# Token ranks by three matmuls with block sums on VectorE, the first expert round outside the branch, and the embedding product split around the token numbers

**Trace summary.** The page is one execution under the profiler, slowest core; times in us unless marked ns, Lnnn a source line. Parts: engine busy times, 40 slices in busy tenths (PEclk is TensorE's granted clock), DMA queues, the critical chain, the costliest instruction groups (busy, mean ns, idle before and its releaser), DMA issues.

```text
span 2325.6 us, 29968 instructions
## 1 busy us (share of the span) xinstructions
PE 2143.8 (92%) x10980; PEld 1755.2 (75%) x10981; DVE 795.0 (34%) x1532; ACT 714.0 (31%) x1137; POOL 549.0 (24%) x257
## 2 busy tenths in 40 slices
PE   5999899997999999869998999978999999999857
PEld 3765467876888887657664678758999999999845
DVE  7453631255220324573536312551101111111044
ACT  4433443334542332443334433331000000000034
POOL 1322123442444444223221234411000000000011
PEclk8999999998999999989999999978999999999978
DMA  4311113332332332222211133226899989999721
GB/s 106 82 46 53 37 46 82 91 90 73 93 107 84 95 111 78 64 51 80 55 43 37 46 82 97 83 91 171 234 262 248 248 238 246 263 235 245 192 83 63
DMA packets 513134, 275.02 MB, mean 118 GB/s; under 512 B 22294, under 2 KB 505110, under 8 KB 513058
## 3 DMA queue, kind: packets, MB, share of 16 engines
q1 hardware_dynamic: 508770, 259.30, 41.3%
q0 software_dynamic: 4288, 14.71, 2.0%
HBM read 264.51 MB, written 9.44 MB: 118 GB/s over the span
## 4 chain that ended last, share of the span: by engine, by line
PE 81%; DVE 7%; issue 5%; ACT 4%; DMA 1%; POOL 1%; DVEq 0%; ACTq 0%; POOLq 0%; SPq 0%
PE ps L1183 25%; PE ps L822 15%; PE ps L823 15%; PE ps L824 15%; PE ps L897 3%; PE ps L872 3%; PE ps L884 2%; DVE rstd L1878 1%; POOL w_lo L720 1%; DVE tmp L2348 1%; ACT w_hi L1407 1%; DVE tmp L1894 1%; DMA x_tok<-in_x_dram 0%; DVE rstd L1874 0%; PE ps L961 0%
## 5 line engine op out<-in xcount | busy, mean ns | idle before, releaser
L720 POOL TENSOR_TENSOR w_lo<-w_raw,w_hi 128x1024 fp32r<-128x1024 f32 (+3 forms) x211 | 515.3, 2443 | 1141.8 <-ACT w_hi L1407 1141.8
L822 PE MATMUL ps<-h_hi,w_hi 128*128 128x512 f32 x1240 | 516.0, 416 | 68.2 <-DVE h_lo L1888 36.0
L823 PE MATMUL ps<-h_lo,w_hi 128*128 128x512 f32 x1240 | 491.4, 396 | 0.0
L824 PE MATMUL ps<-h_hi,w_lo 128*128 128x512 f32 x1240 | 491.3, 396 | 0.0
L1407 ACT ACTIVATE w_hi<-w_raw 128x1024 fp32r<-128x1024 f32 (+1 forms) x211 | 242.4, 1150 | 585.9 <-PE ps L824 585.7
L822 PEld LDWEIGHTS ps<-h_hi,w_hi 128*128 128x128 f32 x1240 | 239.4, 193 | 136.3 <-issue 66.7
L1183 PE MATMUL ps<-hg,ring_a 128*128 128x160 f32 x2048 | 287.1, 301 | 0.9 <-DVE hg L2272 0.9
L1183 PEld LDWEIGHTS ps<-hg,ring_a 128*128 128x128 f32 x2048 | 282.5, 191 | 1.1 <-issue 1.0
L824 PEld LDWEIGHTS ps<-h_hi,w_lo 128*128 128x128 f32 x1240 | 237.7, 192 | 51.8
L823 PEld LDWEIGHTS ps<-h_lo,w_hi 128*128 128x128 f32 x1240 | 238.8, 193 | 49.5 <-issue 5.7
L2254 DVE TENSOR_TENSOR ga<-silu,ps 128x160 f32<-128x160 f32 x88 | 28.3, 321 | 356.8 <-PE ps L1183 356.8
(11 more groups left out here) (268 smaller groups left out, 2629.4 us busy)
## 6 DMA issues: line engine op xcount, KB each, us to landing
w_raw<-in_w_in_dram SPq DMA_DIRECT2D x92, 512.0 KB, 3.7
ring_a<-in_w_exp_gate_dram SPq DMA_DIRECT2D x64, 512.0 KB, 4.9
ring_a<-in_w_exp_up_dram SPq DMA_DIRECT2D x64, 512.0 KB, 4.8
ring_b<-in_w_exp_down_dram SPq DMA_DIRECT2D x32, 704.0 KB, 6.3
ring_a<-in_w_exp_down_dram SPq DMA_DIRECT2D x32, 704.0 KB, 7.9
ring_b<-in_w_exp_gate_dram SPq DMA_DIRECT2D x24, 512.0 KB, 5.8
ring_b<-in_w_exp_up_dram SPq DMA_DIRECT2D x24, 512.0 KB, 5.6
w_raw<-in_w_ffn_gate_dram SPq DMA_DIRECT2D x22, 512.0 KB, 3.8
```

Source lines behind the costliest of these rows:

```text
L720: nc.gpsimd.tensor_tensor(w_lo[:, s, 0:n * width], w_raw[:, s, 0:n * width], w_hi[:, s, 0:n * width].bitcast(F32), ALU.subtract).then_inc( ...
L822: nc.tensor.matmul(dst, wh, hi[:, k, :], start=(first and i == 0), stop=False)
L823: nc.tensor.matmul(dst, wh, lo[:, k, :], start=False, stop=False)
L824: matmul = nc.tensor.matmul(dst, wl, hi[:, k, :], start=False, stop=(last and i == n - 1))
```

**Timings so far.**

| what | us |
|---|---|
| median of 3 runs | 2332.05 (2329.6 to 2334.99) |
| the profiled execution's own time | 2327.59 |
| its span | 2325.6 |
| TensorE busy | 2143.8 (92%) |
| VectorE busy | 795.0 (34%) |
| ScalarE busy | 714.0 (31%) |
| GpSimd busy | 549.0 (24%) |
| share of the chain that ended last | TensorE 81%, VectorE 7%, issue 5%, ScalarE 4% |

**Computes.**

```python
h = rmsnorm(x, ffn_norm[i])
logits = (h @ w_router).astype(jnp.float32)          # [512, 8]
top_val, top_idx = lax.top_k(logits, 2)
top_w = jax.nn.softmax(top_val, axis=-1)
for e in range(8):                                   # D_FF_EXPERT = 1408
    y = y + combine[..., e:e + 1] * swiglu(h, w_gate[e], w_up[e], w_down[e])
x = x + y
g = jax.nn.sigmoid(rmsnorm(x, ple_norm[i]) @ w_ple_gate[i])
x = x + g * (p[i] @ w_ple_proj[i])                   # the embedding product: 256 -> 1024
```

**Patch.**

- The ranks: VectorE first makes running sums of the mask over the token blocks (`earlier`: zero, then four additions, one after another). TensorE then needs three matmuls (4 blocks times 8 experts = 32 columns at once) in place of fourteen of 8 columns.
- The first round of the experts stands outside the loop and the branch on every engine; the loop and the branch remain for rounds 2 to 4, with a second copy of the code.
- `embed(1)` and the wait for all eight evictions stand behind `pick_tokens` of expert 0, and ahead of that of experts 1 to 7. The embedding's PSUM banks are others, so that banks 4 and 5 stay free.

```diff
-PP_BANKS = ((0, 1, 2, 3, 4, 5, 6, 0), (4, 7, 0, 1, 2, 3, 4, 7))
+PP_BANKS = ((0, 1, 2, 3, 4, 5, 6, 0), (7, 0, 1, 2, 3, 6, 7, 0))
...
# SyncE (ScalarE and VectorE in the same way; GpSimd leaves out the branch of round 0)
-                    with turns(sp, ROUNDS, {e_loads: EXPERTS * EXPERT_UNITS}) as r:
-                        with sp.If(sp.value_load(tops[0:1, bass.ds(r, 1)]) > 0):
...
+                    all_experts()
+                    with turns(sp, ROUNDS - 1, {e_loads: EXPERTS * EXPERT_UNITS}) as r:
+                        with sp.If(sp.value_load(tops[0:1, bass.ds(r + 1, 1)]) > 0):
+                            all_experts()
...
# TensorE
-                def pick_tokens():
+                def pick_tokens(e0, e1):
 
-                    for e in range(EXPERTS):
+                    for e in range(e0, e1):
...
-                    t.idx_ready.add(2)
+                    t.idx_ready.add()
...
                     pe.wait_ge(mask_ready, t.mask_ready.next())
-                    for b in range(TB):
-                        for before_b in range(b + 1):
-                            lhs = const[:, K_BEFORE:K_BEFORE + P] if before_b == b else ones
-                            nc.tensor.matmul(ps[:, 5, b * EXPERTS:(b + 1) * EXPERTS], lhs, route[:, 3, before_b, :],
-                                             start=(before_b == 0), stop=(before_b == b))
-                    for b in range(TB):
-                        last = nc.tensor.matmul(ps[:, 5, TB * EXPERTS:(TB + 1) * EXPERTS], ones, route[:, 3, b, :],
-                                                start=(b == 0), stop=(b == TB - 1))
+                    nc.tensor.matmul(ps[:, 5, 0:TB * EXPERTS], const[:, K_BEFORE:K_BEFORE + P], route[:, 3].rearrange("p b e -> p (b e)"),
+                                     start=True, stop=False)
+                    nc.tensor.matmul(ps[:, 5, 0:TB * EXPERTS], ones, earlier[:, 0:TB * EXPERTS], start=False, stop=True)
+                    last = nc.tensor.matmul(ps[:, 5, TB * EXPERTS:(TB + 1) * EXPERTS], ones, earlier[:, TB * EXPERTS:(TB + 1) * EXPERTS], start=True, stop=True)
                     last.then_inc(rank_done, t.rank_done.inc())
-                    embed(0), embed(1)
+                    embed(0)
                     pe.wait_ge(tops_ready, t.tops_ready.next())
-                    pe.wait_ge(pp_ready, t.pp_ready.next(KC))
...
-                        with pe.If(pe.value_load(tops[0:1, bass.ds(r, 1)]) > 0):
-                            pick_tokens()
-                            turn_rows()
-                            gathered_expert(first=True)
...
+                    def all_experts(first_round=False):
+                        pick_tokens(0, 1)
+                        if first_round:
+                            embed(1)
+                            pe.wait_ge(pp_ready, t.pp_ready.next(KC))
+                        pick_tokens(1, EXPERTS)
+                        turn_rows()
+                        gathered_expert(first=True)
...
+                    all_experts(first_round=True)
+                    with turns(pe, ROUNDS - 1, {c: EXPERTS * n for c, n in per_expert.items()} | {t.sel_ready: EXPERTS, t.idx_done: EXPERTS, t.idx_ready: 2,
...
# VectorE
-                V.tensor_tensor(route[:, 3], route[:, 4], route[:, 7], ALU.add).then_inc(mask_ready, t.mask_ready.inc())
+                V.tensor_tensor(route[:, 3], route[:, 4], route[:, 7], ALU.add).then_inc(dve_step, t.dve_step.inc())
+                V.memset(earlier[:, 0:EXPERTS], 0.0).then_inc(dve_step, t.dve_step.inc())
+                for b in range(TB):
+                    dve.wait_ge(dve_step, t.dve_step.now())
+                    add = V.tensor_tensor(earlier[:, (b + 1) * EXPERTS:(b + 2) * EXPERTS], earlier[:, b * EXPERTS:(b + 1) * EXPERTS], r(3, b), ALU.add)
+                    if b < TB - 1:
+                        add.then_inc(dve_step, t.dve_step.inc())
+                add.then_inc(mask_ready, t.mask_ready.inc())
```

More of the change, by code:

```diff
@@ L1 @@
-from contextlib import ExitStack, contextmanager
+from contextlib import ExitStack, contextmanager, nullcontext
 import numpy as np
@@ L380, in build_trunk @@
         dest_f = at("dest_f", [P, 2, TB], F32, at3 + 5312)
+        earlier = at("earlier", [P, (TB + 1) * EXPERTS], F32, at3 + 5440)
         within, share = at("within", [P, 2, TB], F32, at3 + 5376), at("share", [P, 2, TB], F32, at3 + 5408)
@@ new lines, in all_experts @@
+                    def all_experts():
+                        with turns(sp, EXPERTS, {e_loads: EXPERT_UNITS}) as e:
+                            pick = lambda w: w[l // 2, bass.ds(e, 1)].rearrange("o k n -> (o k) n")
+                            gate_w, up_w, down_w = pick(a["w_exp_gate"]), pick(a["w_exp_up"]), pick(a["w_exp_down"])
+                            with turns(sp, FB // 3, {e_loads: RING}) as f:
+                                for n in range(3):
+                                    load_expert(2 * n, cols(gate_w, KC, f * (3 * P) + n * P), KC)
+                                    load_expert(2 * n + 1, cols(up_w, KC, f * (3 * P) + n * P), KC)
+                            for n in range(FB % 3):
+                                load_expert(2 * n, cols(gate_w, KC, (FB - FB % 3 + n) * P), KC)
+                                load_expert(2 * n + 1, cols(up_w, KC, (FB - FB % 3 + n) * P), KC, 2 if n == FB % 3 - 1 else 1)
+                            for m in range(KC):
+                                load_expert((2 * FB + m) % RING, cols(down_w, FB, m * P), FB, 1 if m else 0)
@@ L756, in _ @@
                     for r in range(ROUNDS):
-                        with pool.If(pool.value_load(tops[0:1, r:r + 1]) > 0):
+                        with pool.If(pool.value_load(tops[0:1, r:r + 1]) > 0) if r else nullcontext():
                             def gather_rows(e):
@@ L1309, in _ @@
                                   t.y_taken: KC, t.y_turned: 4, t.yhi_ready: 2, t.ylo_ready: 2}
-                    with turns(pe, ROUNDS, {c: EXPERTS * n for c, n in per_expert.items()} | {t.sel_ready: EXPERTS, t.idx_done: EXPERTS, t.idx_ready: 2,
-                                                t.z_ready: TB, t.z_turned: 2 * TB, t.tokens_added: TB, t.sq_part: TB, t.sum_part: TB}) as r:
-                        with pe.If(pe.value_load(tops[0:1, bass.ds(r, 1)]) > 0):
-                            pick_tokens()
-                            turn_rows()
-                            gathered_expert(first=True)
[L1316 to L1332, removed]
@@ new lines, in all_experts @@
+                    def all_experts(first_round=False):
[6 more added lines that the diff above has]
+                        gathered_expert(first=True)
+                        with turns(pe, EXPERTS - 2, per_expert):
+                            gathered_expert()
+                        gathered_expert(last=True)
+                        turn_outputs(1)
+                        for b in range(TB):
+                            pe.wait_ge(z_ready, t.z_ready.next())
+                            if b == 3:
+                                pe.wait_ge(tokens_added, t.tokens_added.now(back=2))
+                            for half in range(2):
+                                for k in range(KC // 2):
+                                    last = nc.tensor.transpose(ps[:, 2 * (b % 3) + half, k * P:(k + 1) * P],
+                                                               first_tok[:, b, (half * (KC // 2) + k) * P:(half * (KC // 2) + k + 1) * P], ident)
+                                last.then_inc(z_turned, t.z_turned.inc())
+                            t.tokens_added.add()
+                            if b:
+                                total_squares(b - 1)
+                        total_squares(TB - 1)
@@ L1334, in _ @@
+                    all_experts(first_round=True)
+                    with turns(pe, ROUNDS - 1, {c: EXPERTS * n for c, n in per_expert.items()} | {t.sel_ready: EXPERTS, t.idx_done: EXPERTS, t.idx_ready: 2,
+                                                t.z_ready: TB, t.z_turned: 2 * TB, t.tokens_added: TB, t.sq_part: TB, t.sum_part: TB}) as r:
+                        with pe.If(pe.value_load(tops[0:1, bass.ds(r + 1, 1)]) > 0):
+                            all_experts()
                     pe.wait_ge(moe_done, t.moe_done.next())
@@ L1752, in _ @@
                                   t.expert_unit_done: EXPERT_UNITS, t.y_turned: 4, t.yhi_ready: 2, t.y_stored: 32}
-                    with turns(act, ROUNDS, {c: EXPERTS * n for c, n in per_expert.items()} |
-                               {t.tok_landed0: 32, t.tok_landed1: 32, t.tok_landed2: 32, t.tok_landed3: 32, t.z_scaled: TB, t.tokens_added: TB, t.sum_part: TB, t.sq_part: TB}) as r:
[L1755 to L1769, removed]
@@ new lines, in all_experts @@
+                    def all_experts():
+                        take_rows()
+                        gathered_expert(first=True)
+                        with turns(act, EXPERTS - 2, per_expert):
```

(61 more changed lines are left out.)

**Estimate beforehand.** The prediction took a serial chain of about 47 us ahead of the expert products, which TensorE bounds. Transposes starting 6.8 us earlier took 2332.0 to 2325.2 us, with a range from 2319.5 to 2330.

**After the run.** Change in run time: -0.28%.

| | us, median | lowest to highest | executions |
|---|---|---|---|
| before | 2330.14 | 2325.14 to 2335.67 | 8 |
| after | 2323.90 | 2323.16 to 2326.21 | 8 |

The ratio is 0.9972, with a 95% interval from 0.9960 to 0.9984: about 6.5 us faster, and between 3.7 and 9.3 us.

What follows compares the result with a forecast made beforehand.

Steps and rivals of the forecast that it cites:

- Three rank matmuls for fourteen save 4.8 us, and VectorE's sums give 0.9 back: Ranks: three matmuls take 1.3 us, 4.8 off; VectorE's clearing and four additions add 0.9; embed(0) starts 3.8 us earlier.
- The branch at the start of the round costs 1.1 us: Before the experts' token numbers: the 1.1 us behind the last eviction, for loop and branch, goes.
- embed(1) behind expert 0's token numbers takes seven experts' numbers in place of eight behind the evictions: Token numbers: expert 0's take about 1.1 us before embed(1); behind the evictions seven take 8.2 us, where eight took 9.6.
- the fear of a slow embed(1): embed(1) after narrow matmuls: if the granted clock falls (0.51), up to 5 us more and most of the gain lost.
- Expert 0's rows are asked for at once, and so land early: Gather, asked for at about 1571.6 before the weights load, has landed; the 2.33 us wait shrinks to 0.8.
- The first transpose starts 6.8 us earlier: Transposes of gathered rows, ahead of the expert products: start at 1588.4 rather than 1595.2, 6.8 us earlier.
- No change in the expert products: Expert products, after the serial chain: no change expected.
- The gain reaches the end whole: From the chain to the kernel's end: what the chain gives up, 6.8 us, should arrive whole.
- The way to a slower kernel, by the second copy of the code and its fetching: Longer code, skips or fetching cost some 3 us at each of three rounds, plus clock loss: 2337 us; slower, chance 0.07.

**Why the prediction was right, and where it wasn't.**

The prediction took 6.8 us off the time, to 2325.2 us, for three gains on a serial chain ahead of the expert products. Measured were 2323.9 us and a ratio of 0.9972 (0.9960 to 0.9984), which is 6.5 us. The main cause is the shorter rank product. With it alone the kernel took 2325.33 us against 2329.04 us, ratio 0.9984 (0.9973 to 0.9996): 3.7 us. By the traces it won 4.4 us from the head of the routing stage to VectorE's last clearing, as much as the whole change (4.3 us): the first round outside the branch, in a kernel where it had a pause of 6.2 us, lost 1.6 us over that stretch, and the embedding's second half behind expert 0's token numbers won 1.0 (together 3.8, so 0.5 isn't accounted for). One timing doesn't fit this. With the split of the embedding put back and the rest of the change kept, the ratio to the kernel before was 0.9998 (0.9985 to 1.0011), so that by the timing the split would be worth 4 to 6 us; what makes the difference to the 1.0 us of the trace stays open. The kernel with the new ranks and the split, and the first round left in the branch, was not run. Point by point:

- **Three rank matmuls for fourteen save 4.8 us, and VectorE's sums give 0.9 back.** Right. The matmuls took 1.3 us where they had taken 6.1, and TensorE started on them 0.8 us later behind the mask. The embedding began 3.9 us earlier, and in the kernel with the new ranks alone 4.4 us were still there after all experts.
- **The branch at the start of the round costs 1.1 us.** Right as a step. With the first round outside the loop, TensorE starts on the token numbers 0.1 us behind the last eviction, and in the kernel with that alone 0.9 us earlier. What moving it costs at the other end of the stage is told below.
- **embed(1) behind expert 0's token numbers takes seven experts' numbers in place of eight behind the evictions.** Right in kind, and a little better than forecast. Expert 0's numbers took 0.8 us at full clock where 1.1 were put down, and embed(1) ran at full clock (the granted clock was 1.00 from 1573 to 1581 us), so the fear of a slow embed(1) didn't come true. The last seven took 7.7 us, not 8.2.
- **Expert 0's rows are asked for at once, and so land early.** This step failed. The list was ready at 1573.6 us, and the gather started at 1582.29 us, because GpSimd's stream has the low part of the next weights ahead of it (2.34 us from 1579.78), and that waits for ScalarE's high part, which waits for embed(1). GpSimd took its work in the order of its stream; the list that came 8.7 us early didn't pull the gather forward. The price was small: TensorE waited 1.01 us for these rows, where 0.8 had been set for the list. Without the split the first expert product starts 2.0 us later and the end of the stage comes 1.0 us later.
- **The first transpose starts 6.8 us earlier.** It was 7.4 us, and 7.6 us for the first expert product.
- **No change in the expert products.** Missed by 0.8 us: of the 7.6 us, 6.8 are left at their end. A part (0.3) lies in the first products: from the first product to VectorE's first result it takes 7.4 us and not 7.1, TensorE beginning both at half clock. In the other kernels of this study this stretch lies between 6.0 and 7.4 us.
- **The gain reaches the end whole.** This step failed, and the forecast left the term out of its sum: at the end of the stage VectorE's pause over the rounds not taken grew from 3.5 to 6.0 us, 2.5 us on the path. From the head of the stage to its last clearing the profiles differ by 4.3 us, not 6.8. The interval of the timed 6.5 us (3.7 to 9.3) holds both, but the trace gives 4.3: 7.6 won ahead of the expert products, where 6.8 were forecast, then 0.8 and 2.5 lost on terms put at nothing. That 6.5 came so near to 6.8 is luck as far as the trace tells. The forecast also started from 2332.0 us, where the kernel before took 2330.14 over all its runs.
- **The way to a slower kernel, by the second copy of the code and its fetching.** Named with 9 us and a small chance. It is real, and larger than was thought: with the first round outside alone the pause was 24.2 us and the kernel 2348.19 us, ratio 1.0087. With five instructions without use added on VectorE the same kernel took 2328.88 us, with a pause of 6.2 us. The change as made has the short pause (6.0 us), and it seems to lie five instructions away from a loss of 18 us, since the running sums happen to be five instructions on VectorE; the change with its own code moved by five was not run. If so, that is no merit of the change.

What the pause has beyond its shortest goes with instruction loading. In the 24.2 us 12 packets came over the instruction queue 14, in the 6.0 us of the kernel after 2, in the 3.5 us of the kernel before none (one packet of queue 8 came in each of these last two), and with the five instructions added the whole run had 31 again, not 41. The 3.5 us themselves are gone too when rounds 2 to 4 are left out; what they are made of was not tested. The Trainium skill, "Runtime: NRT & Kernel Launch", section "Instruction fetch mechanics", says that a taken branch whose target isn't within the two pages at hand stalls until the page has been loaded; the trace agrees in kind, with those packets inside the pause, though it doesn't name the branch that they belong to. It gives 256 instructions to such a page. A kernel with VectorE's code moved by 243 instructions, which was to put the loop across three such pages, had a pause of 6.2 us and took 2323.81 us, so the measurement doesn't bear out the place worked out from that figure.

**What to carry to other kernels.**

Many small matmuls are worth merging where they stand alone on the chain: 28 records of 8 columns took 6.1 us, and 6 records, four of them of 32 columns, took 1.3, for 0.8 us of additions elsewhere. Where a result is made earlier, look at what stands ahead of its user in that engine's own stream before counting on it. Code that is skipped isn't free: when a loop whose body isn't taken lies on the path, look at the pause behind it and at the packets of the instruction queues after every edit, however small: here five instructions were worth 19 us. Moving a taken round out of such a loop saved 1.1 us at its start and cost 2.5 to 2.7 us at its end in the better placement.

**What the runs showed of the hardware that was not expected.**

- VectorE took 3.5 us to go through three rounds that it doesn't take where the loop's own body had been run just before, and 6.0, 6.2 or 24.2 us where the loop held a second copy, by where the code lay; with the rounds left out it took nothing.
- Five instructions more on VectorE made a kernel 19 us faster (2348.19 to 2328.88 us).
- The profile names such a pause only "issue"; the packets of the instruction queues in the stretch (12 in 24.2 us, 2 in 6.0, none of queue 14 in 3.5) tell how much was loaded in it.
